# Dividing the attention probabilities on ScalarE instead of VectorE, inside a hybrid encoder step

## The chip, the cores and the metric

The kernel runs on one core of one Trainium2 chip. The metric is the time of one execution on the device, in microseconds (us). Three executions of the kernel before took 3075.13, 3077.34 and 3079.35 us; the median is 3077.34 us. The engines are called by the names that the profile uses: PE is TensorE (matmuls), DVE is VectorE, ACT is ScalarE, POOL is GpSimd, SP is SyncE, which issues nearly all DMAs.

## The reference

One layer of a streaming encoder for 256 prompt tokens and 64 sample tokens, which the kernel handles together as 320 columns. The layer is a half-step SwiGLU, a mixing block with three branches (a state space model, 16-head latent attention, 4-head attention into 256 memory tokens), and a second half-step SwiGLU. All arithmetic is fp32. The part that matters here is attention:

```python
def _mla_attend(q_nope, q_rope, q_pos, k_nope, k_rope, v, k_pos):
    s = (einsum("bqhd,bkhd->bhqk", q_nope, k_nope)
         + einsum("bqhr,bkr->bhqk", q_rope, k_rope)) * MLA_SCALE
    visible = (k_pos[None, :] // CHUNK) <= (q_pos[:, None] // CHUNK)
    s = jnp.where(visible[None, None], s, NEG_INF)
    p = jax.nn.softmax(s, axis=-1)
    return einsum("bhqk,bkhd->bqhd", p, v)

def _mem_attend(q, k, v):
    s = einsum("bqhd,bkhd->bhqk", q, k) * MEM_SCALE
    p = jax.nn.softmax(s, axis=-1)
    return einsum("bhqk,bkhd->bqhd", p, v)
```

The softmax of a head is: the largest score of each query, the exponentials with their sum, and the division of each row by its sum.

## The kernel before, in words

All weight products are made in three passes of split fp32: a weight chunk (up to 1024 columns of 128 rows) is loaded by SP into one of three `raw` slots, ACT rounds it into `whi` (`round_w`, L434), POOL takes the difference into `wlo` (`split_w`, L442), and PE multiplies `whi` with the two halves of the activations and `wlo` with the upper half (L482 to L484, L506 to L508, L520 to L522). `whi` and `wlo` have four slots. A round waits until PE is done with the chunk four before (`w_used`), a load until POOL is done with the chunk three before (`w_lo`). The order of every engine is written out by hand; engines meet at semaphores.

Attention lies in the middle of the kernel, at 1223 to 1476 us. It comes in five groups of four heads: the memory heads (mem), three passes of a loop and one unrolled tail for the 16 latent heads (MLA). While the attention of one group runs, PE makes the query, key and value projections of the next group in 12 weight chunks, here called j0 to j11 (`MLA_ORDER`: j0 to j3 and j4 to j7 queries, j8 and j9 keys, j10 and j11 values). Beside the tail PE makes the gate product of the state space branch in 8 chunks, c0 to c7.

For a head h the parts are, with the engine:

- S(h), PE, `score` L1347: scores into PSUM banks 4 and 5. It waits for `exp_ready` of the head before.
- max(h), DVE, `biggest`: three `reduce_max` (L1914), one for each tile of queries, and a scaling of the maxima (L1916), which sets `max_ready`.
- exp(h), ACT, `softmax`: three exponentials with accumulated sums (L982), which set `exp_ready`.
- norm(h), DVE, `normalise`: reciprocals of the sums (L1921) and three multiplications of the probabilities in SBUF (L1925), which set `p_ready`.
- T(h), PE, `turn` L1363: transposes of the probabilities. It waits for `p_ready` and for `pv_out` of the head before.
- take_turned(h), DVE, L1931 and L1933: the transposes into SBUF.
- V(h), PE, `weigh` L1372: the product with the values.
- take_out(h), DVE, L1941: the head's output into SBUF, which sets `pv_out`.

PE has these parts in front of the chunks: S0 before j0, S1 before j2, T0 before j3, V0 before j4, S2 before j5, T1 before j6, S3 and V1 before j7, T2 before j8, V2 before j9, T3 before j10, V3 before j11. ACT has exp(0) to exp(3) ahead of its rounds of j4, j6, j9 and j11. In the tail PE has S0 before c0; S1 and T0 before c1; V0, S2 and T1 before c2; V1, S3 and T2 before c3; V2 before c4; T3 before c5; V3 before c6. ACT has exp(0) to exp(3) ahead of its rounds of c4 to c7.

The projections leave PSUM banks 0 to 3 through DVE: `take_window(g)` copies window g of four, in two halves (L2037 and L2045 for the queries, L2039 and L2047 for the keys, L2041 and L2049 for the values), and each half sets `half_free[0]`. The first chunk of the next window waits for it with its first two banks, so j4 waits for the first half of take_window(0), j8 for that of take_window(1). In the tail it is ACT that empties these banks: `glu_gate(0)` (L1045, sigmoids) stands behind exp(3), and c4 waits for its first half.

In DVE's order for the mem group and the loop (`attention_pass`, L2063), take_window(0) stands behind take_turned(0), and take_window(1) behind take_out(1). `between` are pieces of other work that only the mem group has: copies into `u`, which ACT then rounds into `gyhi` (L1030) and POOL splits, fills for the mask (L2018 to L2023) and copies of the rotary key.

Of the kernel before, what the change touches and what calls it, by code (L numbers as in the profile page):

```python
# [94 lines left out]
NORM = {"mem": 0, "ffn1": 1, "mix": 2, "q": 3, "kv": 4, "ffn2": 5, "fin": 6}  # L95

PREP_LINKS = 9
MLA_LINKS, MERGE_LINKS = 12, 5

AT_MEM, AT_MLA = 0, MEM_HEADS  # L100

# [22 lines left out]
def build(nc, t_in, t_out):  # L124
    with ExitStack() as ctx:
# [3 lines left out]
        def sem(name):  # L129
            return ctx.enter_context(nc.semaphore(name))  # L130
# [240 lines left out]
        max_ready = sem("max_ready")  # L371
        exp_ready = sem("exp_ready")
        p_ready = sem("p_ready")
        p_turned = sem("p_turned")
        pT_ready = sem("pT_ready")
        pv_done = sem("pv_done")
# [30 lines left out]
        def wait(e, s, base, i=None, per=0):  # L407

            e.wait_ge(s, base if i is None else i * per + base)
# [235 lines left out]
        with nc.Block() as block:  # L645
# [151 lines left out]
            def _(e):  # L797
# [179 lines left out]
                def softmax(att, p_sb, h, i=None):  # L977

                    wait(e, max_ready, h + 1, i, 4)
                    for t, (q0, r0, nq, k0, nk, bank, col) in enumerate(att["tiles"]):  # L980
                        r = slice(r0, r0 + nq)
                        ins = e.activation(p_sb[r, att["pcols"][t]:att["pcols"][t] + nk],  # L982
                                           banks[r, bank, col:col + nk], ACT.Exp, scale=att["scale"],
                                           bias=stats[r, 1, t:t + 1], accum_out=stats[r, 2, t:t + 1])
                    ins.then_inc(exp_ready, 1)


                def token_order(a, j):
# [516 lines left out]
            def _(e):  # L1505
                links = [0, None, 0]

                def link(ins):

                    links[0] += 1  # L1510
                    ins.then_inc(dve_link, 1)
                    wait(e, dve_link, links[0], links[1], links[2])
# [403 lines left out]
                    e.tensor_scalar(stats[:, 1, 0:3], stats[:, 0, 0:3], -att["scale"], None,  # L1916
                                    ALU.mult).then_inc(max_ready, 1)

                def normalise(att, h0_, h, p_sb, i=None):
                    wait(e, exp_ready, h0_ + h + 1, i, 4)  # L1920
                    link(e.reciprocal(stats[:, 3, 0:3], stats[:, 2, 0:3]))  # L1921
                    for t, (q0, r0, nq, k0, nk, bank, col) in enumerate(att["tiles"]):
                        r = slice(r0, r0 + nq)
                        a = p_sb[h % 2][r, att["pcols"][t]:att["pcols"][t] + nk]
                        ins = e.tensor_scalar(a, a, stats[r, 3, t:t + 1], None, ALU.mult)  # L1925
                    ins.then_inc(p_ready, 1)

                def take_turned(att, h0_, h, pT, i=None):
                    wait(e, p_turned, h0_ + h + 1, i, 4)
                    n = att["turned"]  # L1930
                    e.tensor_copy(pT[:, 0:n], banks[:, 6, 0:n])  # L1931
                    half = banks[:, 7, 0:256].rearrange("p (a b q) -> p a b q", a=2, b=2)[:, :, 1]
                    ins = e.tensor_copy(pT[:, n:n + 128].rearrange("p (a q) -> p a q", a=2), half)  # L1933
                    ins.then_inc(pT_ready, 1)
# [7 lines left out]

                def heads(att, h0_, p_sb, pT, out):
                    biggest(att, h0_, 0)
                    normalise(att, h0_, 0, p_sb)
                    for h in range(4):
                        if h < 3:
                            biggest(att, h0_, h + 1)
                        take_turned(att, h0_, h, pT)
                        if h < 3:  # L1950
                            normalise(att, h0_, h + 1, p_sb)
                        else:
                            split_h("mix2", x, G_MIX, 0, 2)
                        take_out(att, h0_, h, out(h))
# [108 lines left out]
                def attention_pass(att, A, p_sb, pT, out, base, i=None, between=lambda a: None, after=lambda: None):  # L2063


                    biggest(att, A, 0, i)
                    normalise(att, A, 0, p_sb, i)
                    biggest(att, A, 1, i)
                    take_turned(att, A, 0, pT, i)
                    take_window(0, base, i)  # L2070
                    take_out(att, A, 0, out(0), i)
                    normalise(att, A, 1, p_sb, i)
                    between(0)
                    biggest(att, A, 2, i)
                    take_turned(att, A, 1, pT, i)
                    normalise(att, A, 2, p_sb, i)
                    biggest(att, A, 3, i)
                    take_out(att, A, 1, out(1), i)
                    take_window(1, base, i)
                    take_turned(att, A, 2, pT, i)  # L2080
                    normalise(att, A, 3, p_sb, i)
                    between(1)
                    between(2)
                    take_out(att, A, 2, out(2), i)
                    take_window(2, base, i)
                    take_turned(att, A, 3, pT, i)
                    rotate(0, base, i)
                    rotate(1, base, i)
                    between(3)
                    take_out(att, A, 3, out(3), i)  # L2090
                    after()
                    take_window(3, base, i)
# [190 lines left out]
```

## Time and profile before

| | |
|---|---|
| median of three executions | 3077.34 us |
| profiled execution | 3079.35 us, span 3079.4 us |
| PE | 3040.9 us busy, 99% |
| DVE | 1107.3 us busy, 36% |
| ACT | 1105.4 us busy, 36% |
| POOL | 2115.6 us busy, 69% |
| mean granted PE clock | 0.996 |
| L1925, the multiplications | 60 instructions, at 1230.5 to 1464.0 us |

The span and the execution's own time are the same to a tenth, so nothing lies around the span. Busy time of an engine is the time in which at least one of its instructions ran. The chain of waits is followed back from the last instruction. A row of the timeline gives the start, the time in us, the engine, the line and what is written from what; consecutive instructions of one kind are merged ("x3"), and the bracket gives the idle time before and who ended it. Names lose their buffer numbers, so `mla_p` is either of two buffers.

### The profile page before, as it was taken

Reading aid. Unit: us, or ns where it says so; the run is one execution under the profiler, and the core shown is the slowest. Engines: PE = TensorE matmul, PEld = TensorE weight load, DVE = VectorE, ACT = ScalarE, POOL = GpSimd, SP = SyncE. Lnnn points to the kernel's source line nnn. Section 1 sums busy time; section 2 is a strip of 40 time slices with the busy share of each in tenths; the row PEclk is TensorE's granted clock in tenths of the full one; section 3 lists DMA queues with packets and bytes.
Section 4 is the critical chain, followed back from the end, with each engine's and each line's share of the span. In section 5 each row is a group of like instructions: output and inputs, shape, how many; then the busy total and the mean of one; then the engine's idle time right before and its main releaser. Section 6 shows DMA issues by size and latency. Waiting matters only on the chain.

```text
span 3079.4 us, 52150 instructions
## 1 busy us (share of the span) xinstructions
PE 3040.9 (99%) x20536; PEld 3013.3 (98%) x20536; DVE 1107.3 (36%) x1997; ACT 1105.4 (36%) x1425; POOL 2115.6 (69%) x1351
## 2 busy tenths in 40 slices
PE   8999999999999999999999999999999999999998
PEld 7999999999999999899999999999999999999997
DVE  6745344344432566755612021215212222122213
ACT  6333333333333425324333333334333333333333
POOL 9876666766666857645866666667766666666665
PEclk9999999999999999999999999999999999999999
DMA  6544545555555554323444444444444444444443
GB/s 223 176 154 165 167 155 169 170 170 170 171 167 164 191 203 147 105 79 95 133 151 149 150 150 147 154 150 139 156 150 150 148 148 148 149 149 150 150 150 116
DMA packets 243316, 471.90 MB, mean 153 GB/s; under 512 B 14657, under 2 KB 35713, under 8 KB 241153
## 3 DMA queue, kind: packets, MB, share of 16 engines
q1 hardware_dynamic: 240896, 455.81, 46.4%
q10 hardware_dynamic: 2304, 14.47, 1.3%
q8 instruction: 83, 1.36, 0.2%
q14 instruction: 33, 0.26, 0.0%
HBM read 451.28 MB, written 18.94 MB: 153 GB/s over the span
## 4 chain that ended last, share of the span: by engine, by line
PE 94%; POOL 2%; DVE 2%; DMA 1%; ACT 0%; issue 0%; SPq 0%; POOLq 0%; DVEq 0%; ACTq 0%
PE banks L482 27%; PE banks L484 27%; PE banks L483 27%; POOL wlo L442 2%; PE banks L506 2%; PE banks L508 2%; PE banks L507 2%; PE banks L1347 1%; PE banks L1372 1%; DVE elh L1570 1%; PE banks L520 0%; PE banks L521 0%; PE banks L522 0%; PE banks L1300 0%; PE banks L1288 0%; PE banks L1221 0%
## 5 line engine op out<-in xcount | busy, mean ns | idle before, releaser
L442 POOL TENSOR_TENSOR wlo<-raw,whi 128x1024 fp32r<-128x1024 f32 (+4 forms) x1312 | 2085.9, 1610 | 940.3 <-ACT whi L434 939.8
L434 ACT ACTIVATE whi<-raw 128x1024 fp32r<-128x1024 f32 (+3 forms) x838 | 866.2, 1037 | 1793.3 <-PE banks L484 1462.4
L482 PE MATMUL banks<-hhi,whi 128*128 128x320 f32 (+1 forms) x3888 | 1150.7, 310 | 14.2 <-DVE hlo L1549 10.2
L483 PE MATMUL banks<-hlo,whi 128*128 128x320 f32 (+1 forms) x3888 | 1148.5, 309 | 0.0
L482 PEld LDWEIGHTS banks<-hhi,whi 128*128 128x128 f32 x3888 | 732.4, 188 | 15.1 <-issue 11.5
L483 PEld LDWEIGHTS banks<-hlo,whi 128*128 128x128 f32 x3888 | 732.5, 188 | 0.2
L484 PE MATMUL banks<-hhi,wlo 128*128 128x320 f32 (+1 forms) x3888 | 659.5, 309 | 0.0
L484 PEld LDWEIGHTS banks<-hhi,wlo 128*128 128x128 f32 x3888 | 592.6, 188 | 0.0
L482 PE MATMUL banks<-phi,whi 128*128 128x320 f32 x1408 | 417.6, 310 | 1.9 <-DVE silu_g L1806 1.9
L483 PE MATMUL banks<-plo,whi 128*128 128x320 f32 x1408 | 417.5, 310 | 0.0
L1765 DVE SCALAR_TENSOR_TENSOR x<-banks,x 128x320 f32<-128x320 f32 x412 | 173.3, 483 | 519.5 <-PE banks L484 519.5
L482 PEld LDWEIGHTS banks<-phi,whi 128*128 128x128 f32 x1408 | 265.0, 188 | 2.2 <-issue 2.2
L483 PEld LDWEIGHTS banks<-plo,whi 128*128 128x128 f32 x1408 | 265.1, 188 | 0.0
L484 PE MATMUL banks<-phi,wlo 128*128 128x320 f32 x1408 | 242.8, 309 | 0.0
L484 PEld LDWEIGHTS banks<-phi,wlo 128*128 128x128 f32 x1408 | 216.0, 188 | 0.0
L1823 DVE TENSOR_TENSOR banks<-banks,silu_g 128x320 f32<-128x320 f32 x88 | 43.3, 492 | 399.2 <-PE banks L484 399.2
L1806 DVE TENSOR_TENSOR silu_g<-banks,rstd 128x320 f32<-128x320 f32 x88 | 37.0, 483 | 347.9 <-PE banks L484 346.7
L2139 DVE TENSOR_TENSOR gate<-banks,rstd_mix 128x320 f32<-128x320 f32 x48 | 20.2, 482 | 273.9 <-PE banks L484 273.9
L482 PE MATMUL banks<-mhi,whi 128*128 128x320 f32 x256 | 75.9, 310 | 0.1
L483 PE MATMUL banks<-yalo,whi 128*128 128x320 f32 x256 | 75.8, 309 | 0.0
L482 PE MATMUL banks<-yahi,whi 128*128 128x320 f32 x256 | 75.8, 309 | 0.0
L483 PE MATMUL banks<-mlo,whi 128*128 128x320 f32 x256 | 75.7, 309 | 0.0
(311 smaller groups left out, 2803.8 us busy)
## 6 DMA issues: line engine op xcount, KB each, us to landing
raw<-i_ffn_w_gate SPq DMA_DIRECT2D x176, 512.0 KB, 3.5
raw<-i_ffn_w_up SPq DMA_DIRECT2D x176, 512.0 KB, 3.5
raw<-i_ffn_w_down SPq DMA_DIRECT2D x176, 512.0 KB, 3.7
raw<-i_w_in SPq DMA_DIRECT2D x140, 512.0 KB, 3.5
raw<-i_w_post SPq DMA_DIRECT2D x80, 512.0 KB, 3.7
s_operators<-op ACTq DMA_DIRECT2D x8, 1254.0 KB, 5.6
op<-s_operators SPq DMA_DIRECT2D x8, 1254.0 KB, 5.9
raw<-i_w_uq SPq DMA_DIRECT2D x16, 384.0 KB, 3.3
```

The lines of the kernel that those rows point to most:

```text
L434: e.activation(whi[:, c % SPL, 0:size], raw[:, slot, 0:size], ACT.Copy).then_inc(w_hi, 1)
L442: ins = e.tensor_tensor(wlo[:, c % SPL, s], raw[:, c % RAW, s], whi[:, c % SPL, s].bitcast(F32), ALU.subtract)
L482: e.matmul(out, wh[:, q, s], ahi[:, k + q, 0:cols], start=first and q == 0, stop=False)
L483: return e.matmul(out, wh[:, q, s], alo[:, k + q, 0:cols], start=False, stop=False)
L484: ins = e.matmul(out, wl[:, q, s], ahi[:, k + q, 0:cols], start=False, stop=last and q == n - 1)
L506: e.matmul(out, wh[:, q, s], ahi[:, k + q, 0:cols], start=first and q == 0, stop=False)
L507: return e.matmul(out, wh[:, q, s], alo[:, k + q, 0:cols], start=False, stop=False)
L508: ins = e.matmul(out, wl[:, q, s], ahi[:, k + q, 0:cols], start=False, stop=last and q == n - 1)
L1347: ins = e.matmul(banks[:, bank, col:col + nk], a, b, start=n_ == 0, stop=n_ == len(ops) - 1)
L1765: ins = e.scalar_tensor_tensor(out=x[:, 4 * w + m], in0=banks[:, 4 * half + m, 0:N], scalar=scale, in1=x[:, 4 * w + m], op0=ALU.mult, op1= ...
L1806: ins = e.tensor_tensor(silu_g[:, m], banks[:, m, 0:N], rstd[:], ALU.mult)
L1823: e.tensor_tensor(o, o, silu_g[:, m], ALU.mult).then_inc(prod_set, 1)
```

## The change

ACT multiplies the probabilities by the reciprocals itself, with a Copy activation whose scale is a column of `stats`, right behind its three exponentials. DVE only takes the reciprocals. A new semaphore, `sum_inverted`, goes from DVE to ACT. In the loop and the mem group the reciprocals of heads 1 and 3 also stand earlier in DVE's order than the multiplications did: head 1's ahead of take_window(0), head 3's ahead of take_window(1). The tail's order (`heads`) keeps its places.

```diff
@@
-MLA_LINKS, MERGE_LINKS = 12, 5
+MLA_LINKS, MERGE_LINKS = 8, 5
@@ softmax (ACT)
                     ins.then_inc(exp_ready, 1)
+                    wait(e, sum_inverted, h + 1, i, 4)
+                    for t, (q0, r0, nq, k0, nk, bank, col) in enumerate(att["tiles"]):
+                        r = slice(r0, r0 + nq)
+                        a = p_sb[r, att["pcols"][t]:att["pcols"][t] + nk]
+                        ins = e.activation(a, a, ACT.Copy, scale=stats[r, 3, t:t + 1])
+                    ins.then_inc(p_ready, 1)
@@ DVE
-                def normalise(att, h0_, h, p_sb, i=None):
+                def invert(h0_, h, i=None):
                     wait(e, exp_ready, h0_ + h + 1, i, 4)
-                    link(e.reciprocal(stats[:, 3, 0:3], stats[:, 2, 0:3]))
-                    for t, (q0, r0, nq, k0, nk, bank, col) in enumerate(att["tiles"]):
-                        r = slice(r0, r0 + nq)
-                        a = p_sb[h % 2][r, att["pcols"][t]:att["pcols"][t] + nk]
-                        ins = e.tensor_scalar(a, a, stats[r, 3, t:t + 1], None, ALU.mult)
-                    ins.then_inc(p_ready, 1)
+                    e.reciprocal(stats[:, 3, 0:3], stats[:, 2, 0:3]).then_inc(sum_inverted, 1)
@@ attention_pass (DVE)
                     biggest(att, A, 0, i)
-                    normalise(att, A, 0, p_sb, i)
+                    invert(A, 0, i)
                     biggest(att, A, 1, i)
                     take_turned(att, A, 0, pT, i)
+                    invert(A, 1, i)
                     take_window(0, base, i)
                     take_out(att, A, 0, out(0), i)
-                    normalise(att, A, 1, p_sb, i)
                     between(0)
                     biggest(att, A, 2, i)
                     take_turned(att, A, 1, pT, i)
-                    normalise(att, A, 2, p_sb, i)
+                    invert(A, 2, i)
                     biggest(att, A, 3, i)
                     take_out(att, A, 1, out(1), i)
+                    invert(A, 3, i)
                     take_window(1, base, i)
                     take_turned(att, A, 2, pT, i)
-                    normalise(att, A, 3, p_sb, i)
                     between(1)
```

What that does to DVE's queue, in the loop, around head 3. Before, from take_out(1) (L1941) over take_window(1) and take_turned(2) to the reciprocals and the multiplications of head 3:

```order
L1941 COPY ymla<-banks 128x320
L2037 COPY qn<-banks 128x640 [waits pair_done]
L409 REGISTER_ALU
L2045 COPY qraw<-banks 128x320 [waits w_used]
L1931 COPY mla_pT<-banks 128x384 [waits p_turned]
L1933 COPY mla_pT<-banks 128x128
L1921 RECIPROCAL stats<-stats 128x3 [waits exp_ready]
L409 REGISTER_ALU
L1925 TENSOR_SCALAR mla_p_118<-mla_p_118,stats 128x128 [waits dve_link]
L1925 TENSOR_SCALAR mla_p_118<-mla_p_118,stats 128x256
L1925 TENSOR_SCALAR mla_p_118<-mla_p_118,stats 64x192
```

Now the same stretch, where the line numbers are those of the changed kernel (L1943 is take_out, L1928 the reciprocals, L2039 and L2047 take_window, L1933 and L1935 take_turned):

```order
L1943 COPY ymla<-banks 128x320
L1928 RECIPROCAL stats<-stats 128x3 [waits exp_ready]
L2039 COPY qn<-banks 128x640 [waits pair_done]
L410 REGISTER_ALU
L2047 COPY qraw<-banks 128x320 [waits w_used]
L1933 COPY mla_pT<-banks 128x384 [waits p_turned]
L1935 COPY mla_pT<-banks 128x128
```

The reciprocals with their wait for `exp_ready` moved from behind take_window(1) and take_turned(2) to in front of both; the multiplications are gone.

ACT's queue at the end of the tail, before, from exp(3) to the first sigmoids of glu_gate(0):

```order
L982 ACTIVATE mla_p_118,stats<-banks,stats 128x128 [waits max_ready]
L982 ACTIVATE mla_p_118,stats<-banks,stats 128x256
L982 ACTIVATE mla_p_118,stats<-banks,stats 64x192
L1045 ACT_TABLE_LOAD [waits pair_done]
L1045 ACTIVATE sgl<-banks,gains 128x320 [waits lat_out]
L1045 ACTIVATE sgl<-banks,gains 128x320
```

And now (L983 is the exponential, L991 the multiplication, L1052 the gate):

```order
L983 ACTIVATE mla_p_118,stats<-banks,stats 128x128 [waits max_ready]
L983 ACTIVATE mla_p_118,stats<-banks,stats 128x256
L983 ACTIVATE mla_p_118,stats<-banks,stats 64x192
L991 ACTIVATE mla_p_118<-mla_p_118,stats 128x128 [waits sum_inverted]
L991 ACTIVATE mla_p_118<-mla_p_118,stats 128x256
L991 ACTIVATE mla_p_118<-mla_p_118,stats 64x192
L1052 ACT_TABLE_LOAD [waits pair_done]
L1052 ACTIVATE sgl<-banks,gains 128x320 [waits lat_out]
L1052 ACTIVATE sgl<-banks,gains 128x320
```

Three multiplications and a wait for DVE came between the exponentials and the table load. No other table load was added.

## Rows read from the trace of the kernel before

**Rows 1.** The page: PE's busy time, and the chain by engine.
```profile
PE 3040.9 (99%) x20536; PEld 3013.3 (98%) x20536; DVE 1107.3 (36%) x1997; ACT 1105.4 (36%) x1425; POOL 2115.6 (69%) x1351
PE 94%; POOL 2%; DVE 2%; DMA 1%; ACT 0%; issue 0%; SPq 0%; POOLq 0%; DVEq 0%; ACTq 0%
```
**Rows 2.** Waits of PE, whole span: us in total, times, longest.
```profile
PE banks L1363 <- DVE mem_p L1925: 3.5, 1, 3.5
...
PE banks L482 <- issue: 1.1, 1, 1.1
```
**Rows 3.** Timeline of ACT and DVE, mem group, norm(0): start us, us, what.
```profile
1230.11 0.19 ACT L982 ACTIVATION_READ_ACCUMULATOR mem_p<-banks,stats 64x1 f32 x1
...
1230.34 0.18 DVE L1921 RECIPROCAL stats<-stats 128x3 f32<-128x3 f32 x1 [3.28 <-ACT mem_p L982]
1230.55 6.09 DVE L1925 TENSOR_SCALAR mem_p<-mem_p,stats 128x256 f32<-128x256 f32 x3
```
**Rows 4.** Timeline of PE, mem group: end of j2, T0, T2, start of j8.
```profile
1232.63 0.60 PE L508 MATMUL banks<-cqhi,wlo 128*128 128x320 f32 x3
1236.69 0.87 PE L1363 MATMUL banks<-const,mem_p 128*128 128x128 f32 x6 [3.46 <-DVE mem_p L1925]
...
1255.29 0.84 PE L1363 MATMUL banks<-const,mem_p 128*128 128x128 f32 x6 [0.98 <-DVE ymf L1941]
1255.89 0.45 PE L506 MATMUL banks<-lathi,whi 128*128 128x448 f32 x1
```
**Rows 5.** Windows: stretch, length, busy PE, PEld, DVE, ACT, POOL, PEclk, DMA, GB/s.
```profile
63.40:67.00 3.60, 3.60 (x16) 3.60 (x16) 3.60 (x5) 2.44 (x5) 3.60 (x5) 0.58 0.61 204
...
1238.20:1241.70 3.50, 3.50 (x14) 3.08 (x13) 1.92 (x4) 2.42 (x8) 1.37 (x4) 0.52 0.22 81
...
1482.50:1486.00 3.50, 3.42 (x23) 3.45 (x24) 3.50 (x4) 0.93 (x1) 2.42 (x1) 1.00 0.50 154
```
**Rows 6.** Timeline of DVE, mem group, max(3).
```profile
1252.54 1.20 DVE L1914 TENSOR_REDUCE stats<-banks 128x1 f32<-128x256 f32 x3
1253.77 0.74 DVE L1916 TENSOR_SCALAR stats<-stats 128x3 f32<-128x3 f32 x1
```
**Rows 7.** Timeline of DVE, first pass of the loop, from max(3).
```profile
1305.75 0.99 DVE L1914 TENSOR_REDUCE stats<-banks 128x1 f32<-128x128 f32 x3 [0.23 <-PE banks L1347]
1306.78 0.74 DVE L1916 TENSOR_SCALAR stats<-stats 128x3 f32<-128x3 f32 x1
1307.56 0.49 DVE L1941 COPY ymla<-banks 128x320 f32 x1
1307.96 0.81 DVE L2037 COPY qn<-banks 128x640 f32<-128x640 f32 x1
```
**Rows 8.** Timeline of ACT, same place: first and last of exp(3).
```profile
1307.56 0.37 ACT L982 ACTIVATE mla_p<-banks,stats 128x128 f32<-128x128 f32 x1 [2.71 <-DVE stats L1916]
...
1308.81 0.19 ACT L982 ACTIVATION_READ_ACCUMULATOR mla_p<-banks,stats 64x1 f32 x1
```
**Rows 9.** Timeline of PE, same place: T2, and j8's first matmul.
```profile
1308.15 0.74 PE L1363 MATMUL banks<-const,mla_p 128*128 128x128 f32 x5
1308.91 0.46 PE L506 MATMUL banks<-lathi,whi 128*128 128x448 f32 x1
```
**Rows 10.** Groups by line of ACT: activations with a column as scale; mean ns.
```profile
L811 ACT ACTIVATE hhi<-x,gains 128x320 fp32r<-128x320 f32 x64 | 30.9, 550 | 2.1 <-DVE x L1765 2.1
...
L811 ACT ACTIVATE hhi<-memT,gains 128x256 fp32r<-128x256 f32 x16 | 7.2, 495 | 0.7 <-DMA memT<-i_memT 0.7
```
**Rows 11.** Timeline of DVE, tail: the multiplications of norm(3).
```profile
1463.44 0.89 DVE L1925 TENSOR_SCALAR mla_p<-mla_p,stats 128x128 f32<-128x128 f32 x3
```
**Rows 12.** Timeline of ACT and PE, tail: glu_gate(0) and start of c4.
```profile
1463.21 1.28 ACT L1045 ACT_TABLE_LOAD   x1
1464.51 1.78 ACT L1045 ACTIVATE sgl<-banks,gains 128x320 f32<-128x320 f32 x4
...
1465.51 0.42 PE L506 MATMUL banks<-gyhi,whi 128*128 128x320 f32 x1
```

More of the change, by code:

```diff
@@ L373, in build @@
         p_ready = sem("p_ready")
+        sum_inverted = sem("sum_inverted")
         p_turned = sem("p_turned")
@@ L1944, in heads @@
                     biggest(att, h0_, 0)
-                    normalise(att, h0_, 0, p_sb)
+                    invert(h0_, 0)
                     for h in range(4):
@@ L1950, in heads @@
                         if h < 3:
-                            normalise(att, h0_, h + 1, p_sb)
+                            invert(h0_, h + 1)
                         else:
```

## The prediction

> **What bounds the kernel now.** I read the page first. PE is busy 99% of the span and carries 94% of the chain of waits [rows 1]. So VectorE's time has no price of its own: only what starts PE earlier or later counts, and PE never makes up for a pause. Then I read PE's waits over the whole span. Of those in attention, one is the change's: T0 of the mem group waits 3.46 us for L1925 [rows 2, 4]. The three multiplications behind it took 6.09 us [rows 3], while the same three kinds in the tail took 0.89 us for slightly narrower tiles [rows 11]. In the loop and the tail PE's waits list shows nothing at all between 1283 and 1480 us. There the question is only how close each part comes to being late, so I followed each semaphore in the timelines of DVE, ACT and PE together.
>
> **Part 1, the mem group: less waiting for head 0.** exp(0) ends at 1230.30, the reciprocals at 1230.52 [rows 3]. The multiplications on ACT are not in the trace. The nearest rows are its activations with a column as scale, 495 ns for 256 columns and 550 ns for 320 [rows 10], which is 0.86 ns a column: 385, 440 and 495 ns for 128, 192 and 256. Three in the mem group are 1.49 us, and three in MLA 1.32 us, each a little less where neighbours overlap; I take 1.35 and 1.2. `p_ready` then comes at 1231.9, and PE ends j2 at 1233.1 (its last products end at 1232.63 + 0.60, and the transposes can start 0.1 us before that) [rows 4]. The wait of 3.46 us is gone, with 1.2 us to spare.
>
> With it goes what followed it. The granted clock was 0.52 of 2.4 GHz, nearly the 1.2 GHz level, for the 3.5 us after 1238.2 [rows 5]: 3.5 x 0.48 = 1.7 us lost. And T2 waited 0.98 us for take_out(1), which was late because DVE was [rows 4]. From T0 at 1236.69 to j8 at 1255.89 are 19.2 us; without 1.7 and 0.98 PE has 16.5 us of work there. From 1233.1 that would put j8 at 1249.6, a gain of 6.3 us. This is the upper bound of the gain.
>
> It is not reached, since the reciprocals' new places make new waits. Head 1: take_window(0) now waits for exp(1), which starts behind max(1) and the rounds of j4 and j5 at about 1233.9 and takes 1.6 us; j4 then comes 0.5 us late. Head 3: from the start of S3 to j8 the chain is S3 1.5, the maxima 1.20 and 0.17 to 0.74 [rows 6], about 0.5 until ACT has finished a `gyhi` rounding, exp(3) 1.6 (MLA's took 1.44 with narrower tiles [rows 8]), the reciprocals 0.2, the first half of take_window(1) 0.81 and 0.1 of hand-over, 6.5 us or so; PE's own work in it (S3, V1, j7, T2) is 4.2 us. So j8 waits 2.3 us. The gain is 6.3 - 0.5 - 2.3 = 3.5 us. Its lower bound is 1.5 us: j8's wait may bring the low clock back, 1.7 us, and 0.3 for the rest.
>
> **Part 2, the loop: take_window(1) behind exp(3).** Before, take_out(1) starts at 1307.56 and take_window(1) at 1307.96; its first half ends at 1308.77 and j8 starts at 1308.91 [rows 7, 9]. PE had T2 at 1308.15, and five transposes take about 0.46 us until the next matmul can start, so j8 was already waiting for DVE by 0.3 us. There is no slack. Now the reciprocals of head 3 stand in front, and they wait for exp(3), which starts at 1307.56 and ends at 1309.00 [rows 8]. With 0.17 for the reciprocals and 0.05 of hand-over, take_window(1) starts at 1309.22 instead of 1307.96, 1.26 us later. exp(3) itself depends on L1916, which took 0.74 us here and 0.17 us in other heads; at its shortest all is 0.57 us earlier. So each pass loses 0.7 to 1.26 us; I take 1.1 because POOL is busy with its splits at that moment now too. Three passes: +3.3 us. Queued behind the waiting reciprocals are take_window(1), for which PE waits, and take_turned(2), for which V2 waits, but V2 is 5 us of j8 away. From below: if PE finds cover that I do not see, 0.
>
> The other moved parts cost nothing there. Head 1's reciprocals: exp(1) ends 0.1 us after take_turned(0), so take_window(0) moves by 0.2 us, and j4, which starts 0.4 us after its banks come free, covers that. ACT's rounds behind exp(0), (1), (2), (3) (j4, j6, j9, j11) come 1.4 to 2.7 us later, but PE uses these chunks 7 us and more after their rounds. `p_ready` comes 1.4 us after exp, and every T is 4 us or more behind. DVE's multiplications, up to 2.18 us for head 2, go, but max(3) behind them waited for S3 anyway (0.23 us idle before them) [rows 7]: worth nothing. No DMA is issued by ACT or DVE here; the `raw` loads follow POOL's splits, which stay 6 us ahead of PE.
>
> **Part 3, the tail: glu_gate(0).** The table load starts at 1463.21, as exp(3) ends, the sigmoids at 1464.51; their first pair ends at about 1465.45, and c4's first matmul is at 1465.51 [rows 12]. Again no slack. Now 0.2 for the reciprocals and 1.2 for the multiplications come in front of the table load: +1.4 us, once. Bounds 0.9 (the multiplications as fast as DVE's 0.89 us [rows 11], half of it hidden) and 1.7. The tail's other heads are covered: T0 is the closest, with its transposes 1 us behind `p_ready`.
>
> **The sum.** -3.5 + 3.3 + 1.4 = +1.2 us. On the profiled execution of 3079.4 us that is 3080.6 us; that execution is 2.0 us above the median, so on the median of 3077.3 us the forecast is 3078.5 us. Both ends: -6.3 + 0 + 0.9 = -5.4 us, and -1.5 + 3 x 1.26 + 1.7 = +4.0 us.
>
> **Two rules weighed.** L1925 took 6.09 us where POOL was splitting weights, 0.89 us where POOL was idle [rows 3, 11]. The Trainium skill, "SBUF — State Buffer", in Who interferes with whom, says that a tensor_scalar in a two-port mode and a GpSimd instruction lock each other out of a shared port pair for a whole instruction, and that ScalarE never waits for either. By that the multiplications on ACT cannot stretch; were they stretched to 6.09 us, part 1 would give nothing and the sum would be +4.7 us. A rule speaks against the change: the Trainium skill, "Trainium Architecture — The Big Picture", The five engines, calls simple arithmetic what ScalarE is not for, VectorE being up to about three times faster per element. By three times 0.89 us, an estimate from that page, the tail would lose 1.5 us more and the sum would be +2.7 us. The rows of ACT's own activations say 1.3 us, and I go by them.
>
> **Rivals.**
> A. The new waits are covered and the gain of part 1 stays: ACT and DVE are a little quicker without their contention, L1916 is short, j8 of the loop starts as before. For it: DVE loses 60 instructions. Against it: rows 7 to 9 leave no slack. It gives -3.5 to -5.4 us, about 3073 us on the median.
> B. The clock falls after the new pauses. After the pauses of 2.9 and 3.46 us ahead of the stretches in rows 5 it stood at 0.58 and 0.52; after the one of 1.1 us [rows 2] it stayed at 1.00 [rows 5]. The new pauses of 1.3 to 1.7 us (with the 0.3 us that was there) and of 2.3 us lie between. If each of the five brings the low level, at 1.7 us each, the sum is 1.2 + 5 x 1.7 = +9.7 us, 3087 us, slower. It decides at a pause somewhere between 1.1 and 2.9 us. The Trainium skill, "TensorE: Matmul & The Clock Gate", What's actually happening, says that the throttled level is the default and activity releases it; the trace agrees for the two long pauses and shows nothing in between.
> C. ACT's part is longer than its rows say (a hidden hand-over with each multiplication, or rounds that come too late for PE in the mem group, where two rounds stand between exp(0) and exp(1)). It gives +3 to +5 us, about 3081 us.
>
> **How the numbers follow.** Chances: forecast (-1 to +3 us) 0.65, A 0.17, B 0.08, C 0.10. A measurement of this kernel tells apart about 0.2%, 6 us. Only B, and hardly all of it, is above that; only the end of A, with luck in the runs, below. So faster 0.04, same 0.88, slower 0.08. The range takes in A's middle and C, and 1 us of scatter (the three runs lie within 2 us of their median): 3073.5 to 3083.5 us.
>
> **What would show it.** In the changed profile: T0 of the mem group without a wait, no stretch at half clock at 1238; L991's multiplications at 0.4 to 0.5 us; PE waiting at j8 of the mem group for L2039 (qn) by about 2 us, in each loop pass for L2039 by about 1.1 to 1.5 us, and at c4 for L1052 by 1.4 us. It would be wrong if j8 of the loop starts right behind T2, if c4 follows V2 without a pause, or if PEclk drops behind these waits.

## The result, and the profile after

The kernel with the change takes 3084.22 us (median of 18 executions, 3080.48 to 3086.89); the kernel before takes 3077.36 us in the same comparison (18 executions, 3075.13 to 3082.16). The ratio is 1.0021 with an interval of [1.0015, 1.0027]: 6.9 us or 0.21% slower. The forecast was 3078.5 us, its range ended at 3083.5 us, and "slower" had a chance of 0.08. The profiled execution took 3083.91 us.

The page of the changed kernel, PE's busy time beside the other engines':

```profile
span 3082.1 us, 52138 instructions
PE 3039.8 (99%) x20536; PEld 3012.4 (98%) x20536; DVE 1074.6 (35%) x1937; ACT 1130.9 (37%) x1485; POOL 2115.0 (69%) x1351
```

Against [rows 1], 60 instructions went from DVE to ACT, DVE is 33 us less busy, ACT 26 us more, and PE has the same 20536 matmuls. What is lost is time in which PE waits, and time in which its clock is low. PE's waits over the whole span (us in total, times, longest), the changed kernel:

```profile
PE banks L507 <- DVE qn L2039: 4.9, 4, 1.7
...
PE banks L507 <- ACT sgl L1052: 1.7, 1, 1.7
```

The wait of T0 [rows 2] is gone. Five waits are new, at the places the prediction named: j8 of the mem group, j8 of each loop pass, and c4 of the tail. (Line numbers after the new code are 1 to 7 higher than before.)

**The mem group.** Timelines of DVE, ACT and PE of the changed kernel, from exp(3) to j8 (start us, us, what, idle before and who ended it):

```profile
1251.74 0.19 ACT L983 ACTIVATION_READ_ACCUMULATOR mem_p<-banks,stats 64x1 f32 x1
1251.95 0.18 DVE L1928 RECIPROCAL stats<-stats 128x3 f32<-128x3 f32 x1 [1.87 <-ACT mem_p L983]
1252.05 0.79 DVE L2039 COPY qn<-banks 128x640 f32<-128x640 f32 x1
1252.17 1.43 ACT L991 ACTIVATE mem_p<-mem_p,stats 128x256 f32<-128x256 f32 x3 [0.24 <-DVE stats L1928]
1252.90 0.47 PE L507 MATMUL banks<-lathi,whi 128*128 128x448 f32 x1 [1.71 <-DVE qn L2039]
```

DVE idles 1.87 us for exp(3), takes the reciprocals and only then the window that PE waits for: PE idles 1.71 us. The multiplications on ACT (1.43 us) hold up nobody here.

**The loop.** The same chain in its first pass:

```profile
1305.75 0.17 DVE L1928 RECIPROCAL stats<-stats 128x3 f32<-128x3 f32 x1 [0.98 <-ACT mla_p L983]
1305.85 0.79 DVE L2039 COPY qn<-banks 128x640 f32<-128x640 f32 x1
1305.96 1.26 ACT L991 ACTIVATE mla_p<-mla_p,stats 128x128 f32<-128x128 f32 x3 [0.24 <-DVE stats L1928]
1306.77 0.46 PE L507 MATMUL banks<-lathi,whi 128*128 128x448 f32 x1 [1.05 <-DVE qn L2039]
```

In [rows 9] j8 was about 0.3 us late, by the prediction's reading of the spacing behind T2. Now it waits 1.05 us, and 1.06 us in the two other passes. One row in this chain became shorter, the scaling of head 3's maxima:

```profile
1303.82 0.43 DVE L1923 TENSOR_SCALAR stats<-stats 128x3 f32<-128x3 f32 x1
```

It took 0.74 us in [rows 7], and 0.72 to 0.74 in each pass of the two profiles of before that were compared; here it takes 0.43 or 0.44 in each pass. So exp(3) ends 0.3 us sooner behind S3, and take_window(1) starts 0.86 us later behind S3 than before, not 1.26 us. Why this row is shorter without the multiplications is not shown.

**The tail.** ACT and PE around `glu_gate(0)`:

```profile
1463.08 1.27 ACT L991 ACTIVATE mla_p<-mla_p,stats 128x128 f32<-128x128 f32 x3 [0.24 <-DVE stats L1928]
1464.36 1.28 ACT L1052 ACT_TABLE_LOAD   x1
1465.66 1.78 ACT L1052 ACTIVATE sgl<-banks,gains 128x320 f32<-128x320 f32 x4
...
1466.66 0.41 PE L507 MATMUL banks<-gyhi,whi 128*128 128x320 f32 x1 [1.67 <-ACT sgl L1052]
```

Against [rows 12] the wait for the reciprocals and the multiplications stand in front of the table load, 1.5 us, and c4 waits 1.67 us. Another 0.24 us of delay comes from the same scaling of head 3's maxima, which is longer here than before, so exp(3) starts later behind S3. Before and after:

```profile
1461.55 0.17 DVE L1916 TENSOR_SCALAR stats<-stats 128x3 f32<-128x3 f32 x1
```

```profile
1460.96 0.41 DVE L1923 TENSOR_SCALAR stats<-stats 128x3 f32<-128x3 f32 x1
```

Behind c4's pause the clock falls. Windows of the changed kernel (stretch, length, busy PE, PEld, DVE, ACT, POOL, PEclk, DMA, GB/s), behind the pauses of the mem group, the loop and the tail:

```profile
1253.00:1257.00 4.00, 4.00 (x20) 3.72 (x21) 3.39 (x11) 2.26 (x4) 4.00 (x7) 1.00 0.35 98
1306.80:1310.00 3.20, 3.20 (x16) 2.98 (x17) 0.90 (x3) 1.49 (x2) 3.19 (x6) 1.00 0.69 137
1466.66:1468.16 1.50, 1.50 (x8) 1.50 (x9) 0.00 (x0) 1.50 (x3) 0.00 (x0) 0.82 0.00 0
1468.16:1469.66 1.50, 1.50 (x7) 1.50 (x7) 0.00 (x0) 1.50 (x5) 1.20 (x2) 0.50 0.04 11
1469.66:1471.16 1.50, 1.50 (x8) 1.50 (x7) 0.00 (x0) 0.53 (x2) 1.50 (x3) 0.54 0.00 0
```

PEclk stays at 1.00 behind the first two. Behind the third it falls to 0.50, the 1.2 GHz level; 0.82 and 0.54 are means of windows in which it changed. 1.5 x (0.18 + 0.50 + 0.46) = 1.7 us are lost.

The trace of the kernel before had such a fall too, behind a pause of 1.92 us far ahead of attention, which neither the rows nor the prediction mention:

```profile
244.13 0.41 PE L482 MATMUL banks<-phi,whi 128*128 128x320 f32 x1 [1.92 <-DVE silu_g L1806]
```

```profile
245.63:247.13 1.50, 1.50 (x7) 1.50 (x6) 0.00 (x0) 1.50 (x2) 0.46 (x1) 0.50 0.00 0
```

In the fourteen profiles of this case this pause measures 1.92 to 1.95 us. The clock fell to 0.50 behind it in twelve and stayed at 1.00 in two (before, third, and after again).

So the new waits are near the sizes that were forecast. What is missing is the gain. To see where it went I needed the kernel before in more than one execution.

### The profile page after: what moved, and what is told of

Read it like the earlier page. It is cut to its first block, busy times and chain, and to the rows that moved or that the text cites. A ratio compares the mean times of both kernels' runs of the same rounds, so it can differ in the third digit from the quotient of the medians.

```text
span 3082.1 us, 52138 instructions
## 1 busy us (share of the span) xinstructions
PE 3039.8 (99%) x20536; PEld 3012.4 (98%) x20536; DVE 1074.6 (35%) x1937; ACT 1130.9 (37%) x1485; POOL 2115.0 (69%) x1351
## 4 chain that ended last, share of the span: by engine, by line
PE 93%; POOL 3%; DVE 2%; ACT 1%; DMA 1%; issue 0%; POOLq 0%; DVEq 0%; SPq 0%; ACTq 0%
PE banks L483 27%; PE banks L484 27%; PE banks L485 27%; POOL wlo L443 2%; PE banks L507 2%; PE banks L509 2%; PE banks L508 2%; PE banks L1354 1%; DVE elh L1577 1%; PE banks L1379 1%; PE banks L521 0%; PE banks L522 0%; PE banks L523 0%; PE banks L1307 0%; PE banks L1295 0%; PE banks L1228 0%
```

## The experiments

To compare profiles I cut attention at four starts of PE: S0 of the mem group, S0 of the first loop pass, S0 of the tail, and V3 of the tail. (The mem group's stage runs from the first cut to the second, the loop's from the second to the third, the tail's from the third to the fourth.) These are the four cuts in the changed kernel and, below it, in the kernel before run again (first experiment):

```profile
1224.02 1.56 PE L1354 MATMUL banks<-mkT,qmT 128*128 128x256 f32 x6 [0.51 <-DVE qmT L1978]
...
1278.05 0.38 PE L1354 MATMUL banks<-kn,qn 128*128 128x128 f32 x2
...
1438.03 0.38 PE L1354 MATMUL banks<-kn,qn 128*128 128x128 f32 x2
...
1475.88 0.81 PE L1379 MATMUL banks<-mla_pT,vv 128*128 128x256 f32 x4
```

```profile
1223.55 1.56 PE L1347 MATMUL banks<-mkT,qmT 128*128 128x256 f32 x6 [0.96 <-DVE qmT L1976]
...
1276.27 0.38 PE L1347 MATMUL banks<-kn,qn 128*128 128x128 f32 x2
...
1433.86 0.38 PE L1347 MATMUL banks<-kn,qn 128*128 128x128 f32 x2
...
1468.44 1.21 PE L1372 MATMUL banks<-mla_pT,vv 128*128 128x256 f32 x8
```

The stages of every profile, in us:

| profile of | mem group | loop, 3 passes | tail to V3 | span |
|---|---|---|---|---|
| before, the first one | 57.5 | 157.6 | 34.6 | 3079.4 |
| before again | 52.7 | 157.6 | 34.6 | 3074.4 |
| before, third | 53.3 | 157.8 | 34.6 | 3074.2 |
| before, fourth | 52.8 | 157.7 | 34.6 | 3076.7 |
| **after** | 54.0 | 160.0 | 37.9 | 3082.1 |
| **after again** | 53.9 | 160.0 | 37.9 | 3081.0 |
| late invert | 51.8 | 156.8 | 36.3 | 3074.4 |
| late invert, second | 51.9 | 156.8 | 36.3 | 3074.5 |
| late invert, third | 60.2 | 156.8 | 37.9 | 3082.3 |
| gate first | 55.7 | 160.1 | 34.8 | 3084.3 |
| both back | 51.6 | 156.8 | 34.8 | 3072.6 |
| mem only | 51.2 | 157.6 | 34.6 | 3074.9 |
| rotary key on ACT | 51.2 | 156.8 | 34.8 | 3074.3 |
| loop only | 59.6 | 160.0 | 34.8 | 3087.2 |

For one kernel the loop repeats to 0.2 us and the mem group, without a stall, to 0.6 us; the tail repeats too, except where the clock falls in one profile and not in another (late invert). What lies outside these stages is 2827.5 to 2833.7 us of the span, a spread of 6 us that no part of the change explains (the first wait of PE in the kernel is 9.9 to 11.5 us, and the clock falls at 244 us in most profiles only), so the stages tell more than the spans. The median of the kernel before differs between the comparisons (3076.4 to 3078.0 us); each kernel is held only against its own.

### The kernel before, again

No edit; the kernel before.

> The kernel before, unchanged, for a second profiled execution. Theory N (the profiled execution of before was an unlucky one): the wait of T0 in the mem group, 3.46 us in the first profile, is much shorter or absent in this one, the stretch at half clock behind it is gone, and the span is near 3076 us. Theory R (the wait is always there): T0 waits 3 to 4 us again, with the clock at about 0.5 behind it.

Measured: 3077.42 us (10 executions, 3073.84 to 3083.46), ratio 1.0006 [0.9997, 1.0015]. The profiled execution took 3076.18 us. Its timeline of DVE and POOL at norm(0) of the mem group, the place of [rows 3]:

```profile
1230.02 6.02 POOL L442 TENSOR_TENSOR wlo<-raw,whi 128x96 fp32r<-128x96 f32 x12
1230.52 0.18 DVE L1921 RECIPROCAL stats<-stats 128x3 f32<-128x3 f32 x1 [3.45 <-ACT mem_p L982]
1230.73 2.08 DVE L1925 TENSOR_SCALAR mem_p<-mem_p,stats 128x256 f32<-128x256 f32 x3
```

The three multiplications take 2.08 us, not 6.09, beside the same POOL row (12 splits without a pause). In the first profile it was one of the three that took the time, 5.46 us; it ended at 1236.01, and POOL's row at 1235.86:

```profile
1230.55 5.46 DVE L1925 TENSOR_SCALAR mem_p<-mem_p,stats 128x256 f32<-128x256 f32 x1
```

```profile
1229.98 5.88 POOL L442 TENSOR_TENSOR wlo<-raw,whi 128x96 fp32r<-128x96 f32 x12
```

In the profile of this experiment T0 starts at 1233.26 right behind j2, with no wait, and PE's waits list has nothing for L1925; what remains is T2:

```profile
PE banks L1363 <- DVE ymf L1941: 1.2, 1, 1.2
```

Two more profiles of the same kernel, to see how often that holds:

> The kernel before, a third profile. Theory N: T0 of the mem group waits 0 us if the time is near 3076 us, and 3 to 4 us if it is 3080 us or more. Theory R: it waits 3 to 4 us in either.

Measured: 3075.97 us, span 3074.2 us, T0 without a wait.

> The kernel before, a fourth profile. Theory N again: near 3076 us T0 of the mem group does not wait; at 3080 us or more either T0 waits 3 to 4 us for L1925 or another DVE copy in SBUF beside POOL takes 5 us or more.

Measured: 3078.51 us, span 3076.7 us, again no wait; the multiplications took 2.20 us. So the wait of 3.46 us, and the low clock behind it, are in one profile of four. Of 100 timed executions of the kernel before, 14 are above 3080 us. That these are the ones with the stretched multiplications is a guess: no repeat with such a time was profiled, and the parts outside attention alone vary by 6 us. In every run for which both are listed the execution is 1.7 to 1.8 us longer than its span. By that the first profile, with its span of 3079.4 us, would belong to an execution of about 3081.2 us, in the upper part, and not to the one of 3079.35 us that "Time and profile before" gives for it; the record does not list the two together.

### The changed kernel, again

No edit; the kernel with the change.

> The changed kernel, a second profile. The loop's three waits of 1.07 us, the mem group's 1.7 us and c4's 1.7 us are expected again to 0.1 us. Open is the clock: if it falls behind c4's wait in each execution, T3 comes 8.0 us after V2 again (4.8 before); if that is a matter of where the pause falls, 6.5 us in some.

Measured: 3082.75 us, span 3081.0 us, the same five waits to a tenth (4.9 us in 4, and 1.7), and the clock fell behind c4 again. A window of 1.5 us, 1.5 us behind the end of c4's pause (columns as above):

```profile
1466.96:1468.46 1.50, 1.50 (x8) 1.50 (x7) 0.00 (x0) 1.50 (x5) 1.20 (x2) 0.50 0.06 11
```

With four profiles of before and two of after the ledger is: mem group +1.0 us (54.0 against 52.9, without the first profile of before), loop +2.3, tail +3.3. Together 6.6 us of the 6.9 measured.

### Late invert: head 3's reciprocals at their old place

```diff
                     take_out(att, A, 1, out(1), i)
-                    invert(A, 3, i)
                     take_window(1, base, i)
                     take_turned(att, A, 2, pT, i)
+                    invert(A, 3, i)
```

This is the function that the mem group and the loop share; the tail stays changed.

> The changed kernel, with the reciprocals of head 3 put back behind take_window(1) and take_turned(2), in the mem group and the loop. Both theories expect PE's three waits of 1.07 us at j8 of the loop to go, and the wait of 1.7 us at j8 of the mem group to fall below 0.5 us: 4.5 us less than the changed kernel, a median near 3079.7 us. If the waits go and the median stays above 3083 us, the loss lies elsewhere.

Measured: median 3076.54 us (11 executions) beside 3076.43 us for before, ratio 1.0011 [1.0001, 1.0021]. That is 7.7 us below the changed kernel, where 4.5 were expected. The median hides two groups of times ("heaps" in the expectations): six executions at 3074.0 to 3076.5 us and five at 3083.9 to 3085.6. The profile is of the lower one: the four waits for L2039 are gone, the loop takes 156.8 us (0.9 less than before: with the scaling of head 3's maxima at 0.43 us instead of 0.74, take_window(1) comes that much sooner, and j8 is no longer late), the mem group 51.8, which is 2.2 less than after. c4 still waits 1.7 us, but with no fall of the clock, so the tail is 1.5 us shorter than in after: the tail's loss of 3.3 us is 1.7 for the pause and 1.5 for the clock. The upper heap was not expected. Two more profiles were to catch it:

> The second experiment's kernel again, for a profile. Its times fell in two heaps, 3074 to 3077 and 3084 to 3086 us, and its profile was of the lower. If this execution is of the upper heap, its trace shows where 9 us go. Theory F: in falls of TensorE's clock, each 1.7 us, behind the waits near 0 to 75 us, at the mem group and at c4. Theory P: in one place, a wait that the lower heap does not have. If it is of the lower heap, the trace should be as the first to within 1 us at every part.

> The second experiment's kernel once more, for another profile: theories F and P as for the run before. In the upper heap F expects several stretches at half clock, P one wait of PE that is new.

Measured: 3076.23 us and 3084.11 us, so one of each. (In the second the clock fell behind c4 too, and its tail is 37.9 us.) DVE and POOL of the fast one (`between`, the copies of the rotary key):

```profile
1252.23 2.84 POOL L443 TENSOR_TENSOR wlo<-raw,whi 128x256 fp32r<-128x256 f32 x4
...
1254.98 1.05 DVE L2031 COPY kr<-krraw 64x256 f32<-64x256 f32 x1
...
1255.02 1.75 POOL L1164 TENSOR_TENSOR gylo<-u,gyhi 128x320 fp32r<-128x320 f32 x2
1256.73 2.89 POOL L443 TENSOR_TENSOR wlo<-raw,whi 128x256 fp32r<-128x256 f32 x4
```

and of the long one:

```profile
1253.01 10.70 DVE L2031 COPY kr<-krraw 64x256 f32<-64x256 f32 x1
1263.63 0.18 DVE L2032 COPY kr<-krraw 64x64 f32<-64x64 f32 x1
...
1253.04 1.70 POOL L1164 TENSOR_TENSOR gylo<-u,gyhi 128x320 fp32r<-128x320 f32 x2
1254.69 2.83 POOL L443 TENSOR_TENSOR wlo<-raw,whi 128x256 fp32r<-128x256 f32 x4
1257.47 1.72 POOL L1164 TENSOR_TENSOR gylo<-u,gyhi 128x320 fp32r<-128x320 f32 x2
1259.12 4.44 POOL L443 TENSOR_TENSOR wlo<-raw,whi 128x192 fp32r<-128x192 f32 x8
```

One copy of 64x256 numbers took 10.70 us instead of 1.05: it starts with the POOL row at 1253.04, in the midst of a stretch that POOL works through without a pause, lasts through 16 POOL instructions, and ends at 1263.71, just after that stretch (1263.56). The copy behind it, on an idle POOL, took 0.18. The take-out behind them was late for T3, and the clock fell to 0.50 while PE waited and stayed there behind it:

```profile
PE banks L1370 <- DVE ymf L1943: 5.8, 1, 5.8
```

```profile
1264.00:1268.00 4.00, 3.00 (x11) 2.44 (x11) 3.88 (x8) 0.00 (x0) 0.00 (x0) 0.50 0.29 98
```

It looks the same as the 5.46 us in the first profile of before, at another instruction: a DVE operation from SBUF to SBUF, next to POOL working without a pause, is sometimes kept out until POOL stops. Two more profiles have it. In that of loop only the copy took 10.72 us. In that of gate first it started later in POOL's stretch and took 6.69 us (DVE, then POOL's last row before its pause):

```profile
1258.64 6.69 DVE L2036 COPY kr<-krraw 64x256 f32<-64x256 f32 x1
```

```profile
1262.91 2.28 POOL L443 TENSOR_TENSOR wlo<-raw,whi 128x192 fp32r<-128x192 f32 x4
```

In all four the stalled instruction ends 0.14 or 0.15 us after POOL's last one, while its own length is what was left of the stretch: 5.46, 6.69, 10.70 and 10.72 us. That ties the length to POOL; no experiment took POOL's work away. The Trainium skill, "SBUF — State Buffer", Who interferes with whom, says that whoever issues first gets the shared pair for its whole instruction and the other fully blocks; the trace agrees that the copy is blocked and POOL is not, and differs on how long: here it was 16 POOL instructions, not one. In both profiles the copy starts 0.03 or 0.04 us ahead of the same POOL row (L1164), with POOL pauseless before and behind it, so the rows don't tell what decides it; that stays open.

### Gate first: the tail's head-3 multiplications behind glu_gate(0)

```diff
-                def softmax(att, p_sb, h, i=None):
+                def softmax(att, p_sb, h, i=None, divide=True):
...
-                        softmax(MLA_ATT, mla_p[(c - 4) % 2], AT_MLA + 12 + c - 4)
+                        softmax(MLA_ATT, mla_p[(c - 4) % 2], AT_MLA + 12 + c - 4, divide=c < 7)
...
+                        divide_by_sum(MLA_ATT, mla_p[1], AT_MLA + 15)
```

`divide_by_sum` is the wait and the multiplications of the change, taken out of `softmax`; the last line stands behind `glu_gate(0)`.

> The changed kernel, with the multiplications of the tail's last head put behind glu_gate(0) on ACT. Expected: c4's wait of 1.7 us goes and with it the low clock behind it (0.65 of full speed for 3.4 us, 1.6 us in all): 3 us less than the changed kernel, a median near 3081.2 us. If the clock falls there without the pause, only 1.4 us are won, 3082.8 us.

Measured: 3081.1 us (11 executions, 3079.06 to 3086.12), ratio 1.0012 [1.0003, 1.0021]. c4 waits 0.15 us and the clock stays up:

```profile
1467.90 0.42 PE L507 MATMUL banks<-gyhi,whi 128*128 128x320 f32 x1 [0.15 <-ACT sgl L1056]
```

The tail takes 34.8 us instead of 37.9: 3.1 us for one place in ACT's order, as expected. The remaining 0.2 us against before is not the reciprocals, which no longer stand in front of the gate: the scaling of head 3's maxima takes 0.41 us here too, instead of 0.17. The profiled execution happened to be the longest of the eleven. In the mem group the copy of the rotary key was stalled (6.69 us, above), so the take-out behind it came late and PE waited 1.5 us; that is part of why it was long, and some 4 us more lie outside attention.

### Both back

Both edits together: the division on ACT, with nothing new in front of what PE waits for.

> Both edits together. If the losses add: 7.5 us less than the changed kernel, a median near 3076.7 us. Theory N: the same as before, 3077.4 us, to within 1.5 us, because the mem group's gain was only in the one profile. Theory R: faster than before by the mem group's 5 us or more, 3072 us.

Measured: median 3074.56 us (12 executions) beside 3076.43 us for before, ratio 1.0000 [0.999, 1.0009]: no difference is shown. All five new waits are gone, or 0.2 us; the three stages are 51.6, 156.8 and 34.8 us, all in all 2.0 us less than before's (243.2 against 245.2). The nine lower executions lie at 3072.7 to 3075.2 us, some 2 us below before's median; three lie at 3081.5, 3084.5 and 3086.0, and they eat up the gain. Against the changed kernel 9.7 us went, where 7.5 were expected if the losses add; theory R's gain is not there, and theory N is missed too, by 0.4 us: the median lies 1.9 us below before's, not within 1.5.

### Mem only: the kernel before, with the division on ACT in the mem group alone

```diff
+                    if att is MEM_ATT:
+                        wait(e, sum_inverted, h + 1, i, 4)
+                        for t, (q0, r0, nq, k0, nk, bank, col) in enumerate(att["tiles"]):
...
+                            ins = e.activation(a, a, ACT.Copy, scale=stats[r, 3, t:t + 1])
+                        ins.then_inc(p_ready, 1)
```

The reciprocals stand where `normalise` stood, so the mem group has no new wait. It is part 1's gain by itself.

> The kernel before, with the division on ACT in the mem group alone, reciprocals in their old places. Theory N (T0's wait of 3.46 us is a matter of luck and was in the first profile of before and not in the second): the median stays within 1.5 us of before, and the runs of before at 3080 to 3083 us, about one in six, have no counterpart. Theory R (the mem group's gain is there in every run): 4 to 5 us faster than before, 3072 us.

Measured: 3076.56 us (12 executions) beside 3076.44 us for before, ratio 1.0002 [0.9994, 1.0011]. The group takes 51.2 us against 52.9: 1.7 us in a lower execution, not the 6.3 us by which the prediction bounded the gain. I had expected that the upper executions would vanish with the multiplications. They didn't: three of 12 at 3082.8 to 3086.0 us. Theory N's median came true. That the upper executions are now stalls of the copies behind the multiplications is likely from late invert's profile, not shown: none of them was profiled here.

### Rotary key on ACT: both back, and `take_kr`'s four copies moved from DVE to ACT

```diff
-                    elif a == 2:
-                        take_kr()
...
+                    r = slice(64 * z, 64 * z + 64)
+                    e.activation(kr[r, z, 0:N_P], krraw[r, 0:N_P], ACT.Copy)
+                    ins = e.activation(kr[r, z, N_P + PAST:KEYS], krraw[r, N_P:N], ACT.Copy)
```

> The fourth experiment's kernel (head 3's reciprocals late, glu_gate(0) first), with take_kr's four copies of the rotary key on ACT behind its round of j11, instead of on DVE. Theory L: the upper heap, 8 to 11 us above the lower and seen in 3 of 12 runs of the fourth experiment, is one DVE copy in SBUF that POOL keeps out for as long as it works without a pause; with the copies on ACT the upper heap is gone and the lower stays, so all runs lie at 3072.5 to 3075.5 us, 2 us faster than before. Theory F: the upper heap is the clock, and stays, a run in four at 3081 to 3086 us.

Measured: 3076.07 us (11 executions) beside 3077.95 us (20 of before), ratio 0.9997 [0.9988, 1.0006]. Ten lie at 3073.65 to 3078.38 us, one at 3082.53; theory L wanted all at 3072.5 to 3075.5 us, where only two lie, though the three stages are as short as both back's (51.2, 156.8 and 34.8 us). Over all kernels with the reciprocals late in the mem group and the copies on DVE (late invert, both back, mem only, loop only) 15 of 46 executions are in the upper part; here at most 1 of 11. This speaks for the copies as the cause; with 11 executions it doesn't prove it alone, and the one at 3082.53 is not explained. Its times are steadier than those of the other edited kernels without new waits, but the interval holds 1, so I can't say that it beats the kernel before.

### Loop only: both back, but the early reciprocals kept in the loop

```diff
-                    invert(A, 3, i)
+                    if att is not MEM_ATT:
+                        invert(A, 3, i)
...
+                    if att is MEM_ATT:
+                        invert(A, 3, i)
```

> The fourth experiment's kernel with head 3's reciprocals early again in the loop alone, as in the changed kernel; the mem group and the tail stay mended. If the loop's three waits add as read from the trace (1.07 us each): 3.2 us above the lower heap of the fourth experiment, 3077.3 us, with a wait for L2044 or its like of 3 x 1.07 us and no fall of the clock behind it. If they are made up for elsewhere: 3074.3 us.

Measured: 3079.56 us (9 executions) beside 3077.95 us for before, ratio 1.0011 [1.0002, 1.0021]. Without the three at 3086.8 us and more, the executions lie around 3079.1 us, 3.0 us above the kernel with the rotary key on ACT beside it, and the loop takes 160.0 us instead of 156.8, as expected. The wait, in its profile, and the stalled copy (this was one of those three executions):

```profile
PE banks L507 <- DVE qn L2044: 3.2, 3, 1.1
```

```profile
1255.94 10.72 DVE L2036 COPY kr<-krraw 64x256 f32<-64x256 f32 x1
```

The stall has the same length as late invert's, 10.7 us, and again ends 0.14 us after POOL's stretch does.

## Why the prediction was wrong

**The step that failed: part 1's gain of 3.5 us.** The prediction took T0's wait, the low clock behind it and T2's wait as what the kernel before pays in each execution. They are what one execution paid. In three of four profiles T0 doesn't wait and the clock doesn't fall; there is only T2's wait, 1.1 or 1.2 us, to win, and mem only, part 1's gain by itself, won 1.7 us of stage instead of 6.3. With the prediction's own other terms the sum would then have been -1.2 + 0.5 + 2.3 (mem group) + 3.3 (loop) + 1.4 (tail) = +6.3 us; measured is +6.9; that the two are so close is in part luck, since the terms below miss in both directions. The first profile held two signs of it. The prediction had the stretched time in its hands, 6.09 against 0.89 us for the same three kinds of instruction, and weighed why it is so long, but not whether it is always so long. And it took the span of 3079.4 us for the time of the execution. If the 1.8 us lie around this span as around all others, the profiled execution was about 3.9 us above the median, not 2.0, and slower than each of the three timed ones; something in it was then untypical.

**Second: the clock behind c4, 1.5 us of the tail, was left out.** Rival B held it, at 0.08, as all five pauses or none. It came at one of five, in both profiles of the change. The prediction said that the trace shows nothing between pauses of 1.1 and 2.9 us; it showed the one of 1.92 us at 244 us, with the clock at 0.50 behind it. With the clock's term, -1.2 + 0.5 + 2.3 + 3.3 + 1.4 + 1.5 = +7.8 us. The stages gave +6.6: the mem group +1.0 where these terms have 1.6, the loop +2.3 where they have 3.3, the tail +3.3 where they have 2.9.

**Point by point.** The multiplications on ACT: 1.35 and 1.2 us forecast, 1.43 and 1.26 to 1.27 measured, so going by the rows of ACT's own activations was right, and the factor of three from the Trainium skill's page, weighed in the prediction, is not there: 1.27 against 0.89 us with POOL idle, and in the mem group, beside POOL, 1.43 against 1.2 to 2.6 us for the multiplications that were not stalled. T0 without a wait: right, but no gain against most executions. T2's wait of 0.98 us gone: right. j4 late by 0.5 us: wrong, PE's list shows no wait there. j8 of the mem group: 1.71 us instead of 2.3; the chain from S3 took 6.7 us, near the 6.5 reckoned, but PE's own work beside it was about 4.9 us, not 4.2. The group as a whole lost 1.0 us. The loop: pauses of 1.05 or 1.06 us, just under the 1.1 to 1.5 that were to show it; the loss is 2.3 us instead of 3.3, or 0.77 a pass, inside the 0.7 to 1.26 that the prediction gave. Its formula, how much later `take_window(1)` starts, was right; 1.1 was too near the upper bound, since the scaling of head 3's maxima (L1916) took 0.43 us and not 0.74. c4: 1.67 us, at the upper bound of 1.7 instead of 1.4: 1.5 us came in front of the table load, and exp(3) itself came 0.24 us later. Rival A was right that L1916 is shorter in the loop, but it covers only 0.3 us a pass, and in the tail the row is longer. ACT's rounds too late (rival C): no such wait.

**The range.** It was made of the terms' own bounds around one execution. The -6.3 us of its lower part could only have come in executions like the first; the upper end of +4.0 us lacked the case that the wait was luck. With 1.2 us in place of the 6.3, the same terms reach +9.1 us.

## What to carry to other kernels

A wait or a long instruction that stands once in a profile is a price only when a second profile shows it again: compare the profiled execution's time with the median first, and ask of each term of a gain whether the same instruction is short elsewhere. On an engine that works in order, an instruction that waits belongs behind those that somebody else waits for: two such edits made 6.6 us of loss in these stages into 2.0 us of gain, though the executions as a whole show no gain over the kernel before. Look at the whole list of times, not at the median alone: in late invert five executions of eleven lay some 9 us above the rest, the one of that kind that was profiled had a stalled copy, and the median shows nothing of it.

## What the runs showed of the hardware

- DVE copies of 64x256 numbers from SBUF to SBUF beside POOL's uninterrupted work took 0.71 to 1.07 us in ten profiles, and the first of them 6.69, 10.70 and 10.72 us in three; on an idle POOL the second took 0.29. Head 0's three multiplications took 2.08 to 2.20 us in three profiles of before and 6.09 in one. Each of the four stalls ended 0.14 or 0.15 us after POOL's pauseless stretch did. On ACT the copies took 0.40 and 0.41 us (in the one profile that has them there) and the mem group's three multiplications 1.42 or 1.43 us.
- The clock's two levels show as 1.00 and 0.50 (2.4 and 1.2 GHz). In attention, PE's pauses of 1.05 or 1.06 us left it at 1.00 in all four profiles that have them, and so did the mem group's pauses of 1.7 us, in three profiles. Behind c4's pause of 1.7 us it fell to 0.50 in three of five profiles and cost 1.5 us of the tail; behind the pause of 1.9 us at 244 us it fell in twelve of fourteen. Behind the pause of 3.46 us it was at 0.50, and in the pauses of 5.8 us it had fallen before they ended. What tells the pauses of 1.7 and 1.9 us with a fall from those without stays open.
- An ACT table load took 1.28 us, with or without multiplications in front of it.
